# Expert rows through DRAM and units of 1024 FFN columns, with up tiles of 2 KB rows, in an fp32 mixture-of-experts encoder

**Trace summary.** How to read it: one execution, slowest core, us unless ns; L and a number is a source line. 1 busy time by engine, 2 the same in 40 slices (tenths; PEclk the granted TensorE clock), 3 DMA queues, 4 the chain that set the end, 5 groups by cost and what they waited for, 6 DMA issues and landing times.

```text
span 1532.9 us, 20368 instructions
## 1 busy us (share of the span) xinstructions
PE 1491.2 (97%) x7022; PEld 1227.9 (80%) x7022; DVE 1166.8 (76%) x965; ACT 994.6 (65%) x939; POOL 34.9 (2%) x61
## 2 busy tenths in 40 slices
PE   6999999999999899999999999999999999999996
PEld 5867788887877788888888888888888888888884
DVE  4576444444657588898988888889889898888885
ACT  4675433444566577777767767777777776776774
POOL 2011000000010000000000000000000000000000
PEclk9999999999999799999999999999999999999998
DMA  9724655555540399989989999999999998999991
GB/s 282 277 71 146 213 187 190 192 192 165 173 164 16 136 342 373 371 317 376 374 312 375 379 322 351 382 338 347 382 354 331 377 374 312 377 369 324 364 380 79
DMA packets 187273, 436.24 MB, mean 285 GB/s; under 512 B 7105, under 2 KB 10849, under 8 KB 187233
## 3 DMA queue, kind: packets, MB, share of 16 engines
q1 hardware_dynamic: 185344, 429.91, 78.1%
q0 software_dynamic: 1888, 5.82, 1.6%
HBM read 434.26 MB, written 1.44 MB: 284 GB/s over the span
## 4 chain that ended last, share of the span: by engine, by line
PE 92%; DVE 4%; issue 2%; ACT 1%; DMA 1%; DVEq 0%; SPq 0%; ACTq 0%
PE ps L289 28%; PE ps L291 27%; PE ps L290 27%; DVE w_lo L280 2%; PE ps L1369 2%; PE ps L1298 2%; DVE x L1020 1%; PE ps L1220 1%; PE ps L1231 1%; PE ps L1208 1%; DMA raw<-in_w_in 1%; PE ps L1207 1%; PE ps L1221 0%; DVE uT_lo L906 0%; PE ps L1197 0%
## 5 line engine op out<-in xcount | busy, mean ns | idle before, releaser
L280 DVE TENSOR_TENSOR w_lo<-raw,w_hi 128x2048 fp32r<-128x2048 f32 x410 | 932.2, 2279 | 275.5 <-ACT w_hi L273 274.4
L273 ACT ACTIVATE w_hi<-raw 128x2048 fp32r<-128x2048 f32 x410 | 782.5, 1909 | 429.0 <-PE ps L291 414.4
L289 PE MATMUL ps<-w_hi,xT_hi 128*128 128x512 f32 (+1 forms) x1344 | 527.8, 393 | 6.8 <-DVE w_lo L280 6.8
L291 PE MATMUL ps<-w_hi,xT_lo 128*128 128x512 f32 (+1 forms) x1344 | 520.9, 388 | 0.0
L290 PE MATMUL ps<-w_lo,xT_hi 128*128 128x512 f32 (+1 forms) x1344 | 520.4, 387 | 0.0
L289 PEld LDWEIGHTS ps<-w_hi,xT_hi 128*128 128x128 f32 x1344 | 253.0, 188 | 59.8 <-issue 5.4
L291 PEld LDWEIGHTS ps<-w_hi,xT_lo 128*128 128x128 f32 x1344 | 252.8, 188 | 52.6
L290 PEld LDWEIGHTS ps<-w_lo,xT_hi 128*128 128x128 f32 x1344 | 253.2, 188 | 49.2
L289 PE MATMUL ps<-w_hi,uT_hi 128*128 128x512 f32 (+1 forms) x600 | 233.7, 389 | 3.6 <-DVE uT_lo L906 3.0
L291 PE MATMUL ps<-w_hi,uT_lo 128*128 128x512 f32 (+1 forms) x600 | 232.5, 387 | 0.0
L290 PE MATMUL ps<-w_lo,uT_hi 128*128 128x512 f32 (+1 forms) x600 | 232.2, 387 | 0.0
(11 more groups left out here) (157 smaller groups left out, 642.9 us busy)
## 6 DMA issues: line engine op xcount, KB each, us to landing
raw<-in_moe_w SPq DMA_DIRECT2D x336, 1024.0 KB, 5.6
raw<-in_dense_w SPq DMA_DIRECT2D x42, 1024.0 KB, 5.0
raw<-in_w_in SPq DMA_DIRECT2D x16, 1024.0 KB, 8.1
raw<-in_w_out SPq DMA_DIRECT2D x8, 1024.0 KB, 6.0
raw<-in_w_uq SPq DMA_DIRECT2D x4, 576.0 KB, 6.5
bias<-ext_dram POOLq DMA_DIRECT2D x16, 128.0 KB, 7.8
raw<-in_w_ukv SPq DMA_DIRECT2D x2, 1024.0 KB, 7.3
raw<-in_w_in SPq DMA_DIRECT2D x2, 640.0 KB, 11.2
```

The source lines that it names most:

```text
L273: nc.scalar.activation(w_hi[:, n % HI, 0:w], raw[:, n % RAW, 0:w], ACT.Copy).then_inc(hi_ready, 1)
L280: nc.vector.tensor_tensor(w_lo[:, n % LO, 0:w], raw[:, n % RAW, 0:w], w_hi[:, n % HI, 0:w].bitcast(F32), ALU.subtract).then_inc(lo_ready, 1)
L289: nc.tensor.matmul(out_ap, x_hi, y_hi, start=start, stop=False)
L291: return nc.tensor.matmul(out_ap, x_lo, y_hi, start=False, stop=stop)
```

**Timings so far.**

| what | value |
|---|---|
| median of 3 runs | 1546.63 us (1536.12 to 1547.13) |
| the profiled execution's own time, and its span | 1534.71 us, 1532.9 us |
| busy share of the span | PE 97%, PEld 80%, DVE 76%, ACT 65%, POOL 2% |
| chain that ended last | PE 92%, DVE 4%, issue 2%, ACT 1%, DMA 1% |
| start of the first and of the last gather | 523.4 us; the last gather has its last record at 1390.0 us |
| DMA, whole span | 436.24 MB, mean 285 GB/s |
| DMA in slices of 1/40 of the span | 160 to 220 GB/s in the dense feed-forward, 312 to 382 GB/s in the experts |
| window 110 to 440 us (dense feed-forward) | DMA busy share 0.54 |
| expert tile, issue to landing | 5.6 us |
| DVE `w_lo` split, one 128 x 2048 tile | 2279 ns |
| ACT `w_hi` rounding, one tile | 1909 ns |

**Task.**

```python
def swiglu(x, w1, w3, w2):
    return (jax.nn.silu(x @ w1) * (x @ w3)) @ w2

def moe_swiglu(x, w_router, w1, w3, w2):
...
    logits = (xt @ w_router).astype(jnp.float32)
    top_vals, top_idx = lax.top_k(logits, TOP_K)          # TOP_K = 2, 8 experts
    gates = jax.nn.softmax(top_vals, axis=-1)
...
    xs = xt[row_token].reshape(n_blocks, EXPERT_BLOCK, D)
    def run(args):
        xb, e = args
        return swiglu(xb, w1[e], w3[e], w2[e])
    ys = lax.map(run, (xs, block_expert)).reshape(n_rows, D)
    ys = ys * row_gate[:, None].astype(ys.dtype)
    return jnp.zeros_like(xt).at[row_token].add(ys).reshape(B, S, D)

def reference(x, ...):
    for i in range(DEPTH):                                # DEPTH = 2
        h = rms_norm(x, attn_norm[i])
        c_q, c_kv, k_r, q_b, k_b, v_b = jnp.split(h @ w_in[i], split_points, axis=-1)
        a = mla_attention(c_q, c_kv, k_r, q_norm[i], w_uq[i], kv_norm[i], w_ukv[i])
        b = chunk_attention(q_b, k_b, v_b, rel_bias[i])
        x = x + jnp.concatenate([a, b], axis=-1) @ w_out[i]
        h = rms_norm(x, ffn_norm[i])
        f = swiglu(h, ...) if i % 2 == 0 else moe_swiglu(h, ...)
        x = x + f
    return rms_norm(x, final_norm)
```

**Modification.** It acts on the mixture of experts; the dense feed-forward has the same work and order as before, in functions of its own. A buffer `rows_dram` of 8 x 256 rows of 4 KB is zeroed by GpSimd's DMAs after the first attention. In the first expert VectorE works out a row for each of a token's two choices (`place_rows`), and four indirect DMAs write the normed tokens to these rows. For experts 1 to 7 a DMA loads the 128 rows into SBUF, and TensorE transposes them with 8 transposes (`transpose_slots`). The results of experts 0 to 6 are copied by ScalarE to SBUF and stored over the same rows; in the last expert two pairs of indirect DMAs fetch each token's results, which VectorE adds times the gate. Expert 0 still gathers and expert 7 still scatters on TensorE.

An expert is now three units of 1024 columns and one of 512, in an order in which the transposes of a unit's hidden values stand one group of up tiles later, and silu, product and split of the hidden values are each one instruction over 1024 columns. The tiles are still 42 of 1 MB, and each up tile still has 4 row blocks of 512 columns, that is rows of 2 KB in DRAM. ScalarE's part is left out below: it has the same positions, with `y_copy` as its new step.

```diff
+WIDE = 2 * UNIT
+EXPERT_UNITS = 4
+UP_W1 = (0, 8, 20, 32)
+UP_W3 = (4, 12, 24, 34)
+DOWN = (16, 28, 36, 40)
+GATHER_BANKS = (7, 3)
...
+EXPERT_ROWS = 2 * PASS_SLOTS
...
+        rows_dram = nc.dram_tensor("rows_dram", [EXPERTS * EXPERT_ROWS, D], F32, kind="Internal").ap()
...
+        xg = k_mla[:, :, :, :].rearrange("p b h c -> p (b h c)")[:, 0:D]
+        y_sb = v_mla[:, :, :].rearrange("p b c -> p (b c)")
...
             def expert_tiles(it, e):
-                def of(name):
-                    return t[name][0, bass.ds(e, 1)].rearrange("e a b -> (e a) b")
-                ffn_tiles(MOE, EXPERT_STEPS * it, of("moe_w1"), of("moe_w3"), of("moe_w2"))
+                step = EXPERT_STEPS * it
+                w1, w3, w2 = (t[name][0, bass.ds(e, 1)].rearrange("e (k p) n -> p (e k) n", p=P)
+                              for name in ("moe_w1", "moe_w3", "moe_w2"))
+                def up(j, w, f):
+                    if f < EXPERT_UNITS - 1:
+                        for q in range(4):
+                            first, col = 4 * (q // 2), WIDE * f + UNIT * (q % 2)
+                            load(sp, MOE + j + q, step, w[:, first:first + 4, col:col + UNIT])
+                    else:
+                        for q in range(2):
+                            load(sp, MOE + j + q, step, w[:, 4 * q:4 * q + 4, WIDE * f:FFN])
+                def down(j, c, tiles):
+                    for q in range(tiles):
+                        load(sp, MOE + j + q, step, w2[:, c + 2 * q:c + 2 * q + 2, :])
+                up(UP_W1[0], w1, 0)
+                up(UP_W3[0], w3, 0)
+                up(UP_W1[1], w1, 1)
+                up(UP_W3[1], w3, 1)
+                down(DOWN[0], 0, 4)
+                up(UP_W1[2], w1, 2)
+                up(UP_W3[2], w3, 2)
+                down(DOWN[1], 8, 4)
+                up(UP_W1[3], w1, 3)
+                up(UP_W3[3], w3, 3)
+                down(DOWN[2], 16, 4)
+                down(DOWN[3], 24, 2)
...
+            def clear_slots():
+                pool.wait_ge(x_updated, 4)
+                nc.gpsimd.memset(y_sb, 0.0).then_inc(zeros_set, 1)
+                pool.wait_ge(zeros_set, 1)
+                zeros = bass.AP(y_sb.tensor, y_sb.offset, [y_sb.ap[0], [0, EXPERT_ROWS // P], [1, D]])
+                for e in range(EXPERTS):
+                    rows = rows_dram[EXPERT_ROWS * e:EXPERT_ROWS * (e + 1), :].rearrange("(p j) d -> p j d", p=P)
+                    pool.dma_start(rows, zeros).then_inc(zeros_out, 16)
...
+            def load_slots(it):
+                p, e = divmod(it, EXPERTS)
+                if it > 1:
+                    pool.wait_ge(ga_done, 2 * it)
+                pool.dma_start(xg, slots(e, p)).then_inc(xg_in, 16)
+            def store_y(it):
+                p, e = divmod(it, EXPERTS)
+                pool.wait_ge(y_copied, 2 * (it + 1 - p))
+                pool.dma_start(slots(e, p), y_sb).then_inc(y_stored, 16)
+            def gather_y(k, n, free):
+                if free:
+                    pool.wait_ge(x_acc, free)
+                for b in range(TB):
+                    at = bass.IndirectOffsetOnAxis(ap=row_i[:, k, b:b + 1], axis=0)
+                    pool.indirect_dma_start(out=xn[:, b, :], out_offset=None, in_=rows_dram, in_offset=at).then_inc(yg_in, 16)
+            pool.wait_ge(rows_ready, 1)
+            pool.wait_ge(xn_ready, TB)
+            pool.wait_ge(zeros_out, 16 * EXPERTS)
+            for k in range(2):
+                for b in range(TB):
+                    at = bass.IndirectOffsetOnAxis(ap=row_i[:, k, b:b + 1], axis=0)
+                    pool.indirect_dma_start(out=rows_dram, out_offset=at, in_=xn[:, b, :], in_offset=None).then_inc(xn_scattered, 16)
+            pool.wait_ge(xn_scattered, 64)
+            load_slots(1)
+            for it in range(1, EXPERTS):
+                if it < EXPERTS - 1:
+                    load_slots(it + 1)
+                store_y(it - 1)
+            pool.wait_ge(y_stored, 16 * (EXPERTS - 1))
+            pool.wait_ge(ga_done, 2)
+            gather_y(0, 0, 0)
+            gather_y(1, 1, 2)
+            pool.wait_ge(routed, 1)
+            more = pool.value_load(full_i[0:1, 0:1], min_val=0, max_val=1)
...
+                    def y_copy():
+                        if not (first and p == 0):
+                            act.wait_ge(y_stored, 16 * (it - p))
+                        multiplied(act, MOE + FFN_TILES - 1, step)
+                        for g in range(2):
+                            nc.scalar.activation(y_sb[:, 512 * g:512 * g + 512], bank(4 + g), ACT.Copy).then_inc(y_copied, 1)
+                    for j in range(LEAD, FFN_TILES):
+                        round_hi(act, MOE + j, step)
+                        if j == 6:
+                            silu_of(0)
+                        if j == 14:
+                            hidden_hi(0)
+                        if j == 15:
+                            silu_of(1)
+                        if j == 26:
+                            hidden_hi(1)
+                        if j == 27:
+                            silu_of(2)
+                        if j == 36:
+                            hidden_hi(2)
+                            silu_of(3)
+                        if j == 40:
+                            hidden_hi(3)
                     if not last:
                         gathered_hi(it + 1)
-                ffn(MOE, EXPERT_STEPS * it, DENSE_UNITS + UNITS * it, 1, cut=last, mid=pick_copy, xtra_end=gather_next)
-                if last:
+                        for j in range(LEAD):
+                            round_hi(act, MOE + FFN_TILES + j, step)
+                        y_copy()
+                        return
...
-                    def previous():
-                        if not first:
-                            accumulate(it - 1, e - 1)
-                    def pick_next():
-                        if not last:
-                            dve.wait_ge(st_done, it + 1)
-                            make_pick(it + 1, p, e + 1)
-                    def gather_next():
-                        if not last:
-                            gathered_lo(it + 1)
-                    ffn(MOE, EXPERT_STEPS * it, DENSE_UNITS + UNITS * it, 1, extra=previous, cut=last,
-                        xtra_end=gather_next, mid=pick_next)
-                    for g in range(2):
-                        dve.wait_ge(y_hi_out, 2 * it + g + 1)
-                        if g == 0 and not first:
-                            dve.wait_ge(sct_done, 4 * it)
...
+                    def hidden(f):
+                        w = unit_width(f)
+                        multiplied(dve, last_w3(f), step)
+                        dve.wait_ge(silu_done, u0 + f + 1)
+                        dve.wait_ge(ht_done, u0 + f)
+                        nc.vector.tensor_tensor(hid_wide[:, 0:w], banks(2, w), silu_wide[:, 0:w], ALU.mult).then_inc(hid_done, 1)
+                    def hidden_lo(f):
+                        w = unit_width(f)
+                        dve.wait_ge(ht_hi, u0 + f + 1)
+                        nc.vector.tensor_tensor(uT_lo_flat[:, 0:w], banks(6, w), uT_hi_flat[:, 0:w].bitcast(F32),
+                                                ALU.subtract).then_inc(ht_lo, 1)
+                    for j in range(LEAD, FFN_TILES):
+                        split_lo(dve, MOE + j, step)
+                        if j == 10:
+                            hidden(0)
+                        if j == 12 and first and p == 0:
+                            place_rows()
+                        if j == 14:
+                            hidden_lo(0)
+                        if j == 18:
+                            hidden(1)
+                        if j == 26:
+                            hidden_lo(1)
+                        if j == 30:
+                            hidden(2)
+                        if j == 36:
+                            hidden_lo(2)
+                        if j == 38:
+                            hidden(3)
+                        if j == 40:
+                            hidden_lo(3)
+                        if last and p == 0:
+                            if j == 16:
+                                make_pick(EXPERTS - 1)
+                            if j in (21, 22):
+                                add_gathered(0, gate_now, 0, 0, j - 21)
+                            if j in (32, 33):
+                                add_gathered(1, gate_now, 1, 2, j - 32)
+                    if not last:
+                        gathered_lo(it + 1)
+                        for j in range(LEAD):
+                            split_lo(dve, MOE + FFN_TILES + j, step)
...
+            def place_rows():
+                oh = [rt[:, 4], rt[:, 5]]
+                picked, late, now, gated, at = (rt[:, i] for i in (0, 1, 2, 6, 7))
+                io = bass.AP(iota.tensor, iota.offset, [iota.ap[0], [0, TB], [1, EXPERTS]])
+                place, g = pos[:, :, 0:EXPERTS], gates[:, :, 0:EXPERTS]
```

(189 more changed lines are left out.)

253 lines of the change are left out of this document (128 added, 125 removed).

**Estimate beforehand.** The prediction took TensorE to set the pace in the experts. From 1546.6 us it took 32 for freed queue work, added 3 for address arithmetic and 2 for DMA: about 1519 us, range 1500 to 1547.

**After the run.** The kernel now needs 2.7% less time.

The changed kernel takes 1501.1 us (1496.2 to 1504.09, 4 runs) against 1543.39 us of the kernel before in the same comparison: ratio 0.973, interval 0.968 to 0.978. A second comparison gave 1498.52 against 1537.91 us, ratio 0.973 (0.969 to 0.977). The profiled executions are 1534.71 us before and 1499.76 us after, spans 1532.9 and 1498.0 us.

The account below looks back on a forecast made before the run.

Parts of the forecast that it names:

- Work that leaves TensorE's queue shortens the kernel almost one for one: In the experts, TensorE busy 114.67 of 115 us: work removed from its queue shortens the kernel by nearly its length.
- Net 4.6 us per boundary, seven times: 32 us: Expert boundaries: gather 3.5, scatter 1.8 and two pick transposes 0.2 us go, 8 transposes add 0.9 us; 32 us gained.
- The address arithmetic costs 2 to 4 us in the first expert: First expert: address arithmetic stands between VectorE's splits and takes back 2 to 4 us.
- DMA gives back a few us, as the buffers run dry: Experts' weights and rows need 378 GB/s, near the best slice of 382; dry buffers cost a few us.
- the strongest way to a slower kernel: Experts: queues sustain at most about 360 GB/s, TensorE waits for tiles, about 1556 us; slower by over 1% had 0.10.
- The zeroing falls in the dense stage, where DMA is half idle: Zeroing the rows on GpSimd's queue runs in the dense stage, far ahead of use, with DMA half idle.

**Why the prediction was right in its main mechanism, missed a condition and fell short in size.**

**The main cause.** The time fell because work left TensorE's in-order queue in a stretch where TensorE is the limit, and because nothing else slowed it down in return. From one expert's row work to the next it took 123.90 us before and 118.35 us after. With 4.5 us of matmuls per boundary put back into the changed kernel, and nothing else touched, the period was 122.87 us and the kernel took 1533.76 us, 33 us more than the changed kernel's 1501.1. That is the bulk of the 39 to 42 us between the kernels (1543.39 against 1501.1 us, and 1537.91 against 1498.52 in a second comparison).

**"Work that leaves TensorE's queue shortens the kernel almost one for one."** Right for the changed kernel, as that run shows (4.5 us of matmuls cost 4.5 us). Wrong as a general sentence: it left out what the removed work had covered. With gather and scatter taken out of the kernel before, with its order of work kept, the period fell to 121.17 us only, and TensorE waited 1.0 us for VectorE's product behind the first unit and 1.0 us for the last split. The gather and the scatter had stood in just those gaps. The change fills them otherwise: a group of up tiles of the next unit stands between the first unit's products and its transposes, and two down tiles stand between the last unit's transposes and the products that use them. (So not every unit's transposes stand one group of up tiles later, as the description of the change has it.) With the transposes in their old places, on all three engines, the changed kernel took 1527.07 us, 0.992 of the kernel before where the changed kernel is at 0.973, its period was 121.27 us, and TensorE waited 1.5 and 1.0 us per expert. The prediction gave the new order no term, as if it were neutral; it is what let the freed time count in full. That the one-for-one rule held was in this respect luck.

**"Net 4.6 us per boundary, seven times: 32 us."** This term was mis-sized: each period fell by 5.55 us, and the part behind the first gather by 39.1 us. The prices of gather (3.5 us), scatter (1.8), the two transposes of the pick matrix (0.14 measured against 0.2) and the 8 transposes of the loaded rows (0.8 against 0.9) were right. Left out were 0.9 us per expert. In them is a pause of about 0.5 us that TensorE had once per expert for a split that came late after VectorE's four additions (in the kernel before a matmul at 797.97 us came 0.72 us after the one before it, against 0.23 us; with gather, scatter and additions taken out no such wait is left). For the other 0.4 us the cause is argued and not run: fewer breaks between transposes and products, as 28 hidden transposes stand in 4 groups instead of 7.

**"The address arithmetic costs 2 to 4 us in the first expert."** A little too much: it held VectorE 3.8 us (565.74 to 569.54), but VectorE had room, and TensorE waited 1.4 us there.

**"DMA gives back a few us, as the buffers run dry."** This term was wrong in size: it was nothing. At 380 to 384 GB/s TensorE waited for nothing behind the first expert up to 1380 us, and ScalarE waited 4.0 us in all for tiles (all of it before 660 us). The caution had a ground, though. With 3.1 MB of needless reads added in each of six experts, the queues gave 395 GB/s where 407 were asked for, TensorE waited 15.4 us in all, and the kernel took 1530.12 us. So the strongest way to a slower kernel, queues that end at 360 GB/s, fails: they carried 381, and the run with added reads puts their end some 4% above that. The Trainium skill, in "DMA: Bandwidth & Descriptors", section "Where 436 GB/s comes from", states that about 358 GB/s of the HBM side bind a transfer between HBM and SBUF; by that rule an expert's 45.1 MB would take 126 us, an estimate, and the change would have been slower. The measurement decides: 381 GB/s without a wait of TensorE, 395 with. The Trainium skill's "HBM Reference", section "Specifications (TRN2)", says that a core that streams alone measures well above its share of 358, and with that the traces agree.

**"The zeroing falls in the dense stage, where DMA is half idle."** Right: from 100 to 380 us TensorE is busy 277.58 us with and without it, while the share of time in which the DMA engines are busy goes from 0.53 to 0.61.

In sum: the predicted 1546.6 - 32 + 3 + 2 gave 1519; with 39 for the experts, of which the 1.4 us of arithmetic are already taken, and nothing for the DMA, the same sum gives 1508. Of the 7 us that are left to 1501.1, 3 are the kernel before itself, whose median in that comparison was 1543.39 us and not 1546.63; the rest is within the spread of single runs, 8 us for the changed kernel and 11 for the one before. The forecast gain was 28 us and the measured one 42. The time lies 1.1 us above the lower end of the predicted range, 1500 us, and the second comparison's 1498.52 us below it, so the range was too narrow on the fast side.

**What to carry to other kernels.**

Where one in-order engine is the limit, price what leaves its queue at full length, but look at what stood behind the removed work: if the next instruction needs a result that another engine was making meanwhile, put other work there, or part of the gain turns into a wait. Move all engines' places together: with the transposes put back to their old places on TensorE, a first product one split too late on VectorE and the last copy and split one tile too early on ScalarE and VectorE cost some 20 us (1548.71 against 1527.07). And ask how near the second limit is before and after: a change that speeds up the consumer raises the demand on the queues.

**What the runs showed that was not expected.**

- The stretch ahead of the experts isn't constant from execution to execution. The first gather starts at 523.4 us in the kernel before, at 527.6 and 526.0 us in two profiles of the changed kernel, and at 531.6 us in the kernel before without gather and scatter, which has no zeroing and the same work up to there as the kernel before. In the profile with the gather and scatter time put back it starts at 529.7 us, in the two with the transposes in their old places at 536.8 and 531.5, all with the changed kernel's work up to there. The mean granted clock differs too: 1.00 from 440 to 460 us in the first, 0.87 in the second; in the kernel without gather and scatter it was 0.92 from 40 to 100 us, where the first has 1.00. So the 4.2 us that the changed kernel's profile lost there can't be put down to the change. What made the clock fall in the attention stages was not tried.
- A full fp32 matmul of 128 columns held the queue twice as long as a transpose of the same size: 16 in 3.49 us, 0.218 us each and two records each, against 8 in 0.80 us, 0.10 us each.
- A DMA busy share of 1.03 was not yet the end of the queues. From 700 to 1160 us the share was 0.98 at 356 GB/s (before), 1.03 at 381 (changed) and 1.04 at 395 (with added reads); the time from issue to landing of a 1 MB tile told more, 5.6, 7.3 and 9.3 us in the same order.
